# Two 64-row gate matmuls per column group in a hybrid decoder step on eight cores

## The chip, the cores and the metric

The kernel runs on all eight cores of one Trainium2 chip, the same program on each, with no exchange between cores. The time of a run is the device time of the slowest core in microseconds. The kernel before took 464.62 us in the median of three runs (463.59 to 490.78). The execution that was profiled took 464.64 us; its slowest core, core 7, has a span of 462.6 us from its first to its last instruction, and all times in rows below are microseconds from the start of that span.

## The reference, cut to what matters

One layer of a decoder trunk: an RMS norm, one input projection, two branches side by side (a gated delta network, "GDN", and an RG-LRU), an output projection and a SwiGLU feed-forward part. The change touches the gates of the RG-LRU branch alone. After a causal convolution its 512 features are eight blocks of 64, and each block has two 64 by 64 weights:

```
xb = x.reshape(B, T, RG_BLOCKS, RG_BW)                                  # 8 blocks of 64
gate_r = sigmoid(einsum("bthi,hij->bthj", xb, w_a).reshape(B, T, D_RG) + b_a)
gate_i = sigmoid(einsum("bthi,hij->bthj", xb, w_i).reshape(B, T, D_RG) + b_i)
a = exp(-RG_C * gate_r * softplus(-lam));  u = sqrt(1 - a*a) * (gate_i * x)
h = scan of (a, u) over time
```

## The kernel before, in words

Features lie on partitions, 128 at a time, and time lies along the free axis. Each core takes 1024 prompt positions and its 8 sample positions; with three history columns between them the convolved row has WC = 1035 columns. So the RG-LRU branch is four "x tiles" (j = 0 to 3), each of two 64-feature blocks on partitions 0 to 63 and 64 to 127.

**Gates.** `rg_w[:, j, q, :]` is a 128 by 128 weight, block diagonal (64 by 64 blocks of the r gate for q = 0, of the i gate for q = 1). The 1035 columns go in three groups, `GATE_GROUPS`, of 346, 346 and 343. For each group n and each q, `rg_gate(j, n, q)` issues one f32 matmul (line 693) of `rg_w` and the convolved row `rb_xc` into one PSUM bank, and ScalarE's `gate_tanh(j, n)` (line 1087) takes the bank with one tanh per q, with a per-partition bias, into `rb_r` or `rb_i`. That is six matmuls and six tanh per x tile, 24 of each in all. A sigmoid is a tanh here, with the constants folded in.

**Banks and waits.** A bank is used again for a later group, so the matmul of group n waits for a tanh of group n-1: `rg_tanh` counts finished tanh, six per tile. `rg_gate` waits for count 1+q at n = 1 and 4+q at n = 2; at n = 2 both q use one bank. The gates of tiles 0 to 2 are issued inside the projection of a later weight tile (`GATES_BESIDE`: u = 4, 7, 9). That projection has three column groups of eight steps f, each step three matmuls (`contract`, lines 136 to 138), and its groups 1 and 2 need banks that the gates used: they wait for `rg_tanh` 3 and 6. Group 0 of the gates is issued at step 1 of the first column group, group 1 at step 5, and the two matmuls of group 2 at steps 1 and 5 of the second column group. Tile 3 is different: all its six gates share bank 6, each waits for the tanh of the one before, and they stand one by one between the steps t = 2 and t = 3 of the chunk recurrence (`GATES_IN`).

**Order on ScalarE.** It is written out by hand. In the first x tile: tanh of group 0, `first_tap(3)`, tanh of groups 1 and 2, `high_part(6)`, then the whole-row functions of `gate_decay` (tanh, exp, square root, with table loads between). In the second: `square_keys(4)`, tanh of groups 0 and 1, `exp_decay(5)`, `first_tap(6)`, `square_keys(5)`, tanh of group 2, `exp_decay(6)`, `gate_decay`. `exp_decay` and `square_keys` belong to a pipeline over chunks c of 128 positions: TensorE transposes keys (line 671), ScalarE squares them, GpSimd makes `kscale`, VectorE's `weigh` (line 1380) scales the products, GpSimd builds the next decay row, TensorE sums it (line 661), ScalarE takes its exponential, and the next `turn_stat` on TensorE waits for that exponential. In the recurrence, `last_tanh` stands ahead of `copy_z` (line 1219) and of `take` (line 1210), which the next TensorE steps read.

**VectorE and GpSimd.** VectorE's `recur(j)` reads `rb_r` and `rb_i` once all six tanh of a tile are done, ending in a scan (line 1413). After chunk 8 VectorE runs `eliminations` (lines 435, 438), one small dependent operation after another.

Of the kernel before, what the change touches and what calls it, by code (L numbers as in the profile page):

```python
# [16 lines left out]
ACT = mybir.ActivationFunctionType  # L17
# [2 lines left out]

CORES = 8
P = 128
D = 1024
KT = D // P
SEQ = 1024
LS = 8
T = SEQ + LS
NC = SEQ // P
MT = NC + 1
R = 4  # L30
H = 4
FF = 2816
FT = FF // P
EPS = 1e-6
BANK = 512
# [4 lines left out]
W = HIST + SEQ + HIST + LS  # L40
WC = W - HIST
S0 = SEQ + HIST
GATE_GROUPS = [(0, 346), (346, 346), (692, 343)]
OWN0 = SEQ - P
NO = P + LS
NQ = NO + HIST + 1
Q0 = T - NQ
WQ = P + HIST + HIST + LS
BL = 32
# [91 lines left out]
def build(nc, i, o, scratch):  # L141

    A = Plan(nc, (nc.sbuf_base + 31) // 32 * 32)
    psum = nc.alloc_psum_tensor("psum", [P, 8, BANK], F32)
# [6 lines left out]
    rg_par = A("rg_par", [P, 4, R])  # L151
    rg_calc = A("rg_calc", [P, 4, R])
# [7 lines left out]
    alog = A("alog", [P, 2 * H])  # L160
    gnw, gscale = A("gnw", [P, 1]), A("gscale", [P, 1])
# [10 lines left out]
    acomp8, xt8 = A("acomp8", [H, LS, LS]), A("xt8", [H, LS, LS])  # L172
    junk = A("junk", [P, H, P])
    xtmp_low = junk[:, :, :].rearrange("p h m -> p (h m)")
    rg_w = A("rg_w", [P, R, 2, P])
    h_own = A("h_own", [P, R, NO])
    rs_b = A("rs_b", [P, T])
    xq = A("xq", [P, KT, NQ])
# [10 lines left out]
    rb_xc, rb_r, rb_i, rb_t = (A(f"rb_{n}", [P, WC]) for n in ("xc", "r", "i", "t"))  # L189
# [20 lines left out]
    for at, n in ((ring_at, 8), (ht_at, 8), (kv_at, 4), (kv_at + (4 * H * WC + 31) // 32 * 32, 4), (early_at, 4)):  # L210
        E = Plan(nc, at)
        plain += [E(f"plain{len(plain) + m}", [P, KT, P]) for m in range(n)]
    E = Plan(nc, ht_at + 8 * 4 * D)
    rest_at = E.at
# [54 lines left out]
    gate_mm, rg_tanh, rg_t, rg_sq, rg_vec, rg_fin = (  # L269
        S(n) for n in ("gate_mm", "rg_tanh", "rg_t", "rg_sq", "rg_vec", "rg_fin"))  # L270
# [11 lines left out]
        for n in ("masked", "q_tr", "sq_q", "eps_done", "qk_mm", "mq_done", "o1_mm", "o2_mm", "o_done", "osq_done",  # L282
# [28 lines left out]
    first_consts = ((expo[:, :], i["expo"]), (cst[:, :, :], i["cst"]))  # L311
    more_consts = ((gw_raw[:, :, :], i["w_gates"]), (rg_par[:, :, :], i["rg_par"]), (rg_h0[:, :], i["rg_h0"]),
                   (keep[:, :], i["keep"]), (hist[:, :, :], i["hist"]), (conv_w[:, :, :], i["conv_w"]),
                   (alog[:, :], i["alog"]), (gnw[:, :], i["gnw"]), (rg_w[:, :, :, :], i["rg_w"]))
    NFIRST, NMORE = 16 * len(first_consts), 16 * len(more_consts)

    def bank(b, n=P, m=BANK):
# [103 lines left out]
    def gate_bank(j, n, q):  # L421

        return 6 if j == R - 1 else 3 * (GATE_TILES[j] % 2) + (1 + q if n < 2 else 2)
# [24 lines left out]
    with nc.Block() as block:  # L448
# [119 lines left out]
        def _(eng):  # L568
# [113 lines left out]
            def rg_gate(j, n, q):  # L682

                a, m = GATE_GROUPS[n]
                if n == 0 and q == 0:
                    eng.wait_ge(conv, 3 * (U_X[j] + 1))
                if j == R - 1:
                    eng.wait_ge(rg_tanh, 6 * j + 2 * n + q)
                elif n == 1:
                    eng.wait_ge(rg_tanh, 6 * j + 1 + q)  # L690
                elif n == 2:
                    eng.wait_ge(rg_tanh, 6 * j + 4 + q)
                eng.matmul(psum[:, gate_bank(j, n, q), 0:m], rg_w[:, j, q, :], rb_xc[:, a:a + m],  # L693
                           start=True, stop=True).then_inc(gate_mm, 1)

            for u in range(2, NBIG):
                unit_ready(u)
                eng.wait_ge(evac_done, u - 1)
                for n in range(3):
                    at = 3 * u + n - PREP  # L700
                    for f in range(KT):
# [12 lines left out]
                        if u in GATES_BESIDE:  # L714
                            j = GATES_BESIDE[u]
# [279 lines left out]
        def _(eng):  # L995
# [81 lines left out]
            def gate_tanh(j, n, parts=(0, 1)):  # L1077

                a, m = GATE_GROUPS[n]
                if n == 0 and j and 0 in parts:  # L1080
                    eng.wait_ge(rg_fin, 4 * j)
                elif n == 0 and j == 0:
                    eng.wait_ge(prefix, 3)
                for q in parts:
                    row = (rb_r, rb_i)[q]
                    eng.wait_ge(gate_mm, 6 * j + 2 * n + q + 1)
                    eng.activation(row[:, a:a + m], psum[:, gate_bank(j, n, q), 0:m], ACT.Tanh, scale=0.5,
                                   bias=rg_calc[:, q, j:j + 1]).then_inc(rg_tanh, 1)

            def gate_decay(j, *parts):  # L1090

# [204 lines left out]
            for f in range(FT):  # L1296
                b = f % 2
# [667 lines left out]
def lay_out(v):  # L1965

    f = lambda n: np.asarray(v[n], np.float32)
    c = np.ascontiguousarray
    feat = lambda a: a.reshape(a.shape[:-1] + (-1, P))
    all_cores = {}  # L1970
# [11 lines left out]
    all_cores["w"] = units  # L1982
    all_cores["w_gates"] = c(w4[:, :, starts["z"] + hk:].transpose(1, 0, 2))
    all_cores["norms"] = c(np.stack([feat(a) for a in (f("norm1")[0], f("norm2")[0], f("final_norm"))]).transpose(2, 0, 1))
    all_cores["rg_par"] = c(np.stack([feat(f(n)[0]) for n in ("rg_conv_b", "rg_ba", "rg_bi", "rg_lambda")]).transpose(2, 0, 1))
    all_cores["conv_w"] = c(np.concatenate([feat(f("gdn_conv_w")[0]), feat(f("rg_conv_w")[0])], 1).transpose(2, 1, 0))
    all_cores["alog"] = c(np.broadcast_to(np.concatenate([f("gdn_A_log")[0], f("gdn_dt_bias")[0]]), (P, 2 * H)))
    rw = np.zeros((P, R, 2, P), np.float32)
    half = P // 2
    for q, n in enumerate(("rg_wa", "rg_wi")):  # L1990
        for b in range(2 * R):
            s = b % 2 * half
            rw[s:s + half, b // 2, q, s:s + half] = f(n)[0][b]
    all_cores["rg_w"] = rw
    all_cores["gnw"] = c(f("gdn_norm_w")[0][:, None])
    both = np.arange(P)[:, None] % (2 * H) == np.arange(2 * H)
# [2 lines left out]
    a, b = np.arange(P)[:, None], np.arange(P)[None, :]  # L1999
# [3 lines left out]
    for n in range(CORES):  # L2003
        i = dict(all_cores)
        rows = np.zeros((T, D), np.float32)
        rows[SEQ - P * (n + 1):SEQ] = f("x_prompt")[0, :P * (n + 1)]
# [39 lines left out]
```

## Time and profile before

| | before |
|---|---|
| median of three runs | 464.62 us |
| profiled execution | 464.64 us, span 462.6 us on the slowest core |
| TensorE busy | 425.5 us, 92% of the span, 3160 matmul records |
| VectorE busy | 245.2 us, 53% |
| ScalarE busy | 156.1 us, 34%, 323 instructions |
| GpSimd busy | 146.1 us, 32% |
| chain that ended last | TensorE 66%, VectorE 15%, "issue" 6%, ScalarE 5%, GpSimd 5%, DMA 2% |
| share of the chain at the gate matmuls (line 693) | 2.4% |

Busy time tells which engine is full; the chain tells which work, step by step, set the end. An engine's idle time off that chain costs nothing. In rows of the timeline, "x4" means four records merged into one row, and a bracket gives the engine's idle time ahead of it and what ended it. PE is TensorE's matmul side, PEld its weight loads, DVE VectorE, ACT ScalarE, POOL GpSimd, SP the queue that issues DMAs. A matmul's length includes the way through the array, so the distance from start to start tells what one costs in a stream.

### The profile page before, as it was taken

The page shows a single profiled execution, that of the slowest core. Times are in us where ns is not written, and L with a number is a line of the kernel's source. Part 1 is how long each engine was busy: PE and PEld are TensorE (multiplying, and loading weights), DVE is VectorE, ACT ScalarE, POOL GpSimd, SP SyncE. Part 2 cuts the span into 40 slices and gives each one's busy share as a digit, 9 for nine tenths or more (in the row PEclk, how much of TensorE's full clock was granted, in tenths as well). Part 3 has the DMA queues.
Part 4 walks back from the last instruction along what each step waited for, and adds up shares of the span by engine and source line. Part 5 has one row for each costly group of instructions (what it writes and reads, how often), then busy time and mean ns, then how long its engine had stood idle before and what let it go on. Part 6 is the DMA issues. An engine that isn't in the chain of part 4 may idle for free.

```text
span 462.6 us, 7978 instructions; the slowest of 8 cores (459.2 to 462.6 us)
## 1 busy us (share of the span) xinstructions
PE 425.5 (92%) x3160; PEld 402.2 (87%) x3160; DVE 245.2 (53%) x456; ACT 156.1 (34%) x323; POOL 146.1 (32%) x241
## 2 busy tenths in 40 slices
PE   0999999999899959996998999989999999999993
PEld 0997899988787949996997898889999999999993
DVE  1891762485626879999678788965121111110002
ACT  3861552783257325231321364222310000021110
POOL 1302568234843779882224323322000000000000
PEclk9999989999999979997998999989999999999997
DMA  7852011001020312224850594069998898900001
GB/s 194 263 183 92 0 47 47 25 22 52 6 64 0 64 46 94 91 92 155 211 204 1 151 280 170 3 238 349 301 309 317 272 305 282 287 26 0 1 1 48
DMA packets 29252, 61.23 MB, mean 132 GB/s; under 512 B 12448, under 2 KB 14752, under 8 KB 29216
## 3 DMA queue, kind: packets, MB, share of 16 engines
q1 hardware_dynamic: 29216, 60.73, 41.8%
q8 instruction: 25, 0.41, 0.4%
q14 instruction: 11, 0.09, 0.1%
HBM read 58.53 MB, written 2.19 MB: 131 GB/s over the span
## 4 chain that ended last, share of the span: by engine, by line
PE 66%; DVE 15%; issue 6%; ACT 5%; POOL 5%; DMA 2%; POOLq 0%; DVEq 0%; SPq 0%; ACTq 0%
PE psum L966 18%; PE psum L983 9%; PE psum L736 5%; PE psum L136 5%; PE psum L137 5%; PE psum L138 5%; DVE xt L438 3%; PE psum L873 3%; DVE xtmp L435 2%; PE psum L693 2%; PE psum L782 2%; PE psum L742 2%; PE psum L794 2%; PE psum L767 2%; DMA xs<-in_x_t 2%
## 5 line engine op out<-in xcount | busy, mean ns | idle before, releaser
L136 PE MATMUL psum<-ht,w_hi 128*128 128x344 f32 x288 | 102.9, 357 | 11.8 <-DVE w_lo L1324 11.8
L137 PE MATMUL psum<-ht,w_hi 128*128 128x344 f32 x288 | 94.1, 327 | 0.0
L138 PE MATMUL psum<-ht,w_lo 128*128 128x344 f32 x288 | 93.8, 326 | 0.0
L966 PE MATMUL psum<-hfs,plain 128*128 128x136 f32 x704 | 81.9, 279 | 0.0
L966 PEld LDWEIGHTS psum<-hfs,plain 128*128 128x128 f32 x704 | 81.7, 190 | 0.0
L136 PEld LDWEIGHTS psum<-ht,w_hi 128*128 128x128 f32 x288 | 56.0, 194 | 15.2 <-issue 13.9
L137 PEld LDWEIGHTS psum<-ht,w_hi 128*128 128x128 f32 x288 | 56.0, 195 | 3.3 <-issue 2.2
L138 PEld LDWEIGHTS psum<-ht,w_lo 128*128 128x128 f32 x288 | 55.9, 194 | 0.0
L1701 DVE TENSOR_TENSOR gu<-psum,rs_own 128x272 f32<-128x272 f32 x22 | 9.7, 442 | 63.4 <-PE psum L966 63.4
L983 PE MATMUL psum<-hh,plain 128*128 128x136 f32 x352 | 42.1, 279 | 0.0
L983 PEld LDWEIGHTS psum<-hh,plain 128*128 128x128 f32 x352 | 41.4, 190 | 0.0
L408 POOL TENSOR_TENSOR w_lo<-w_raw,w_hi 128x1024 fp32r<-128x1024 f32 x9 | 23.8, 2649 | 23.8 <-ACT w_hi L998 23.8
L1301 ACT ACTIVATE sg<-gu 128x136 f32<-128x136 f32 x22 | 7.0, 317 | 71.8 <-DVE gu L1701 71.8
L1677 DVE TENSOR_TENSOR xo<-xo,psum 128x136 f32<-128x136 f32 x16 | 4.7, 295 | 47.1 <-PE psum L983 39.2
L736 PE MATMUL psum<-xq,plain 128*128 128x140 f32 x192 | 26.3, 297 | 0.0
L445 POOL TENSOR_TENSOR uu<-cst,d_all 128x512 f32<-128x512 f32 x8 | 10.4, 1294 | 48.4 <-PE psum L767 48.4
L736 PEld LDWEIGHTS psum<-xq,plain 128*128 128x128 f32 x192 | 25.4, 204 | 0.0
L1358 DVE TENSOR_TENSOR raw<-psum,rs_b 128x344 f32<-128x344 f32 (+1 forms) x36 | 16.6, 502 | 14.8 <-PE psum L138 11.2
L693 PE MATMUL psum<-rb_xc,rg_w 128*128 128x346 f32 (+1 forms) x48 | 18.8, 497 | 5.1 <-DVE rb_xc L1369 5.1
L1369 DVE SCALAR_TENSOR_TENSOR rb_xc<-raw,conv_w,rb_xc 128x1035 f32<-128x1035 f32 x12 | 20.3, 1695 | 3.9 <-ACT rb_xc L1050 3.7
L1369 DVE SCALAR_TENSOR_TENSOR kk<-raw,conv_w,kk 128x1035 f32<-128x1035 f32 x12 | 16.8, 1402 | 10.3 <-ACT kk L1053 10.0
L1380 DVE SCALAR_TENSOR_TENSOR uu<-psum,kscale,eg 128x128 f32<-128x128 f32 x32 | 9.0, 344 | 21.8 <-POOL kscale L1819 12.7
(247 smaller groups left out, 721.3 us busy)
## 6 DMA issues: line engine op xcount, KB each, us to landing
plain<-in_w SPq DMA_DIRECT2D x86, 512.0 KB, 6.5
w_raw<-in_w SPq DMA_DIRECT2D x10, 512.0 KB, 4.0
xs<-in_x_t SPq DMA_DIRECT2D x8, 516.0 KB, 7.6
w_raw<-in_w SPq DMA_DIRECT2D x2, 384.0 KB, 9.1
xo<-in_x_t SPq DMA_DIRECT2D x1, 544.0 KB, 10.4
out_y<-hf SPq DMA_DIRECT2D x2, 272.0 KB, 2.7
rg_w<-in_rg_w SPq DMA_DIRECT2D x1, 512.0 KB, 5.4
scratch_a<-uu SPq DMA_DIRECT2D x32, 16.0 KB
```

The source lines that it names most:

```text
L136: pe.matmul(out, w_hi, x_hi, start=start, stop=False)
L137: pe.matmul(out, w_hi, x_lo, start=False, stop=False)
L138: return pe.matmul(out, w_lo, x_hi, start=False, stop=stop)
L408: eng.tensor_tensor(w_lo, w_raw, f32(w_hi), ALU.subtract).then_inc(lo_done[way(u)], 1)
L438: eng.tensor_tensor(x[:, r0:r1, j + 1:], x[:, r0:r1, j + 1:], part, ALU.subtract).then_inc(sem, 1)
L693: eng.matmul(psum[:, gate_bank(j, n, q), 0:m], rg_w[:, j, q, :], rb_xc[:, a:a + m], start=True, stop=True).then_inc(gate_mm, 1)
L736: mm = eng.matmul(small_bank(u), plain[home(u)][:, f, :], xq[:, f, :], start=f == 0, stop=f == KT - 1)
L873: mm = eng.matmul(bank(b, P, NO), plain[home(u)][:, f, :], mixs[f], start=f == 0, stop=f == KT - 1)
L966: mm = eng.matmul(bank(2 * (f % 2) + q, P, NO), plain[home(u)][:, d, :], hfs[:, d, :], start=d == 0, stop=d == KT - 1)
L983: mm = eng.matmul(bank(4 + d % 2, P, NO), plain[home(u)][:, n % KT, :], hh[:, f, :], start=f == 0, stop=f == FT - 1)
L1358: eng.tensor_tensor(row[:, HIST + a:HIST + e], big_bank(u, n)[:, 0:e - a], rs_b[:, a:e], ALU.mult)
L1369: eng.scalar_tensor_tensor(out=dst, in0=raw[u % 2][:, q:q + WC], scalar=taps(u, q), in1=dst, op0=ALU.mult, op1=ALU.add).then_inc(conv, 1)
```

## The change

One weight per x tile instead of two, still 128 by 128. Rows 0 to 63 (the even block) hold its r block in columns 0 to 63 and its i block in columns 64 to 127; rows 64 to 127 (the odd block) hold i in columns 0 to 63 and r in columns 64 to 127. A gate matmul now has 64 rows: q = 0 reads partitions 0 to 63 of weight and row, q = 1 partitions 64 to 127, and each writes all 128 partitions of its bank. So a bank holds r of its block on that block's own partitions and i on the other half. Two tanh over 64 partitions take one bank: one straight into `rb_r`, one from the other half into `rb_i`, which moves 64 partitions. The second alone counts up `rg_tanh`, so all counts stay. The column groups become 512, 512 and 11. The bias of the i gate is stored with its halves exchanged. `rg_w` shrinks from 512 KB to 256 KB.

```diff
-GATE_GROUPS = [(0, 346), (346, 346), (692, 343)]
+GATE_GROUPS = [(0, BANK), (BANK, BANK), (2 * BANK, WC - 2 * BANK)]
...
-    rg_w = A("rg_w", [P, R, 2, P])
+    rg_w = A("rg_w", [P, R, P])
...
-                eng.matmul(psum[:, gate_bank(j, n, q), 0:m], rg_w[:, j, q, :], rb_xc[:, a:a + m],
+                half = slice(q * HALF, (q + 1) * HALF)
+                eng.matmul(psum[:, gate_bank(j, n, q), 0:m], rg_w[half, j, :], rb_xc[half, a:a + m],
                            start=True, stop=True).then_inc(gate_mm, 1)
...
                 for q in parts:
-                    row = (rb_r, rb_i)[q]
+                    own, other = slice(q * HALF, (q + 1) * HALF), slice((1 - q) * HALF, (2 - q) * HALF)
                     eng.wait_ge(gate_mm, 6 * j + 2 * n + q + 1)
-                    eng.activation(row[:, a:a + m], psum[:, gate_bank(j, n, q), 0:m], ACT.Tanh, scale=0.5,
-                                   bias=rg_calc[:, q, j:j + 1]).then_inc(rg_tanh, 1)
+                    eng.activation(rb_r[own, a:a + m], psum[own, gate_bank(j, n, q), 0:m], ACT.Tanh, scale=0.5,
+                                   bias=rg_calc[own, 0, j:j + 1])
+                    eng.activation(rb_i[own, a:a + m], psum[other, gate_bank(j, n, q), 0:m], ACT.Tanh, scale=0.5,
+                                   bias=rg_calc[other, 1, j:j + 1]).then_inc(rg_tanh, 1)
...
-    rw = np.zeros((P, R, 2, P), np.float32)
-    half = P // 2
+    rw = np.zeros((P, R, P), np.float32)
     for q, n in enumerate(("rg_wa", "rg_wi")):
         for b in range(2 * R):
-            s = b % 2 * half
-            rw[s:s + half, b // 2, q, s:s + half] = f(n)[0][b]
+            s, out = b % 2 * HALF, (b + q) % 2 * HALF
+            rw[s:s + HALF, b // 2, out:out + HALF] = f(n)[0][b]
```

## Rows read from the trace of the kernel before

**Rows 1.** Busy us by stretch: span, PE, PEld, DVE, ACT, POOL, clock, DMA share, GB/s.
```profile
75.00:90.00 15.00, 15.00 (x87) 13.77 (x86) 5.41 (x7) 8.29 (x11) 7.53 (x11) 1.00 0.10 37
125.00:145.00 20.00, 19.55 (x111) 16.65 (x112) 8.71 (x19) 10.34 (x28) 9.01 (x16) 1.00 0.16 37
190.00:215.00 25.00, 20.66 (x130) 20.38 (x130) 23.32 (x58) 5.52 (x5) 17.39 (x34) 0.94 0.33 124
250.00:270.00 20.00, 20.00 (x173) 17.78 (x173) 14.06 (x33) 7.88 (x19) 7.57 (x23) 1.00 0.49 142
```

**Rows 2.** Chain of waits in order of time: start us, us, what.
```profile
85.33 0.55 ACT rb_i L1087
...
134.15 0.86 PE psum L661 x2
...
253.72 0.58 PE psum L693 x2
254.30 0.89 PE psum L817 x8
```

**Rows 3.** Line view of the gate matmuls: count, ns min/median/max, first and last start, forms.
```profile
L693 PE MATMUL psum<-rb_xc,rg_w x48: 449/454/947, 76.0 to 265.6; 128*128 128x346 f32 x32, 128*128 128x343 f32 x16
```

**Rows 4.** Timeline of ScalarE, two sizes: start us, us, engine, line, operation, shapes.
```profile
41.63 0.45 ACT L1033 ACTIVATE gt<-psum 16x344 f32<-16x344 f32 x1 [10.08 <-PE psum L604]
...
45.03 0.60 ACT L1039 ACTIVATE rs_b<-psum 128x512 f32<-128x512 f32 x1 [0.44 <-PE psum L622]
```

**Rows 5.** Timeline of TensorE around matmuls of 16 and of 8 rows.
```profile
54.85 1.97 PEld L634 LDWEIGHTS psum<-expo,gt 16*128 16x128 f32 x18 [0.21 <-issue]
...
154.64 0.32 PE L137 MATMUL psum<-ht,w_hi 128*128 128x344 f32 x1
154.80 0.32 PE L138 MATMUL psum<-ht,w_lo 128*128 128x344 f32 x1
155.05 0.22 PE L663 MATMUL psum<-es,cst 8*8 8x32 f32 x2
...
155.46 0.32 PE L137 MATMUL psum<-ht,w_hi 128*128 128x344 f32 x1
```

**Rows 6.** Timeline of the first x tile.
```profile
79.84 1.16 ACT L1053 ACTIVATE kk<-raw,conv_w 128x1035 f32<-128x1035 f32 x1 [1.96 <-POOL raw L1730]
...
80.90 0.53 ACT L1087 ACTIVATE rb_r<-psum,rg_calc 128x346 f32<-128x346 f32 x1
...
81.33 0.54 ACT L1087 ACTIVATE rb_i<-psum,rg_calc 128x346 f32<-128x346 f32 x1
...
82.09 0.74 PE L693 MATMUL psum<-rb_xc,rg_w 128*128 128x343 f32 x2
```

**Rows 7.** Timeline of the second x tile.
```profile
132.36 1.32 PE L693 MATMUL psum<-rb_xc,rg_w 128*128 128x346 f32 x4
...
135.05 0.60 ACT L1062 ACTIVATE eg<-psum 128x512 f32<-128x512 f32 x1 [0.78 <-PE psum L661]
...
135.79 0.60 PE L671 MATMUL psum<-cst,kk 128*128 128x128 f32 x4
```

**Rows 8.** Timeline of VectorE and TensorE after the third x tile.
```profile
189.38 1.34 DVE L1358 TENSOR_TENSOR raw<-psum,rs_b 128x344 f32<-128x344 f32 x3
...
213.99 1.12 PE L742 MATMUL psum<-cst,kk 128*128 128x128 f32 x4 [4.34 <-DVE raw L1360]
```

**Rows 9.** Timeline of the fourth x tile, in the recurrence.
```profile
248.47 1.30 PE L693 MATMUL psum<-rb_xc,rg_w 128*128 128x346 f32 x2
...
250.77 0.66 ACT L1219 ACTIVATE z_new<-psum 128x256 f32<-128x256 f32 x2 [0.34 <-PE psum L806]
...
255.03 0.76 PE L693 MATMUL psum<-rb_xc,rg_w 128*128 128x346 f32 x2
```

**Rows 10.** Timeline around the arrival of the gate weights.
```profile
31.30 0.26 ACT L1029 ACTIVATE gw<-gw_raw 128x64 fp32r<-128x64 f32 x1 [0.18 <-DMA rg_w<-in_rg_w]
...
38.92 0.33 PE L601 MATMUL psum<-ht,gw 128*16 128x344 f32 x1
```

More of the change, by code:

```diff
@@ L22 @@
 P = 128
+HALF = P // 2
 D = 1024
@@ L313, in build @@
                    (keep[:, :], i["keep"]), (hist[:, :, :], i["hist"]), (conv_w[:, :, :], i["conv_w"]),
-                   (alog[:, :], i["alog"]), (gnw[:, :], i["gnw"]), (rg_w[:, :, :, :], i["rg_w"]))
+                   (alog[:, :], i["alog"]), (gnw[:, :], i["gnw"]), (rg_w[:, :, :], i["rg_w"]))
     NFIRST, NMORE = 16 * len(first_consts), 16 * len(more_consts)
@@ L1984, in lay_out @@
     all_cores["norms"] = c(np.stack([feat(a) for a in (f("norm1")[0], f("norm2")[0], f("final_norm"))]).transpose(2, 0, 1))
-    all_cores["rg_par"] = c(np.stack([feat(f(n)[0]) for n in ("rg_conv_b", "rg_ba", "rg_bi", "rg_lambda")]).transpose(2, 0, 1))
+    par = [feat(f(n)[0]) for n in ("rg_conv_b", "rg_ba", "rg_bi", "rg_lambda")]
+    par[2] = np.roll(par[2], HALF, 1)
+    all_cores["rg_par"] = c(np.stack(par).transpose(2, 0, 1))
     all_cores["conv_w"] = c(np.concatenate([feat(f("gdn_conv_w")[0]), feat(f("rg_conv_w")[0])], 1).transpose(2, 1, 0))
     all_cores["alog"] = c(np.broadcast_to(np.concatenate([f("gdn_A_log")[0], f("gdn_dt_bias")[0]]), (P, 2 * H)))
-    rw = np.zeros((P, R, 2, P), np.float32)
-    half = P // 2
+    rw = np.zeros((P, R, P), np.float32)
     for q, n in enumerate(("rg_wa", "rg_wi")):
         for b in range(2 * R):
-            s = b % 2 * half
-            rw[s:s + half, b // 2, q, s:s + half] = f(n)[0][b]
+            s, out = b % 2 * HALF, (b + q) % 2 * HALF
+            rw[s:s + HALF, b // 2, out:out + HALF] = f(n)[0][b]
     all_cores["rg_w"] = rw
```

## The prediction

> **What bounds the kernel now.** I read the page first (TensorE busy 92% of the span), then busy time by stretch, the chain of waits, and the timeline around each x tile. By stretch [rows 1], TensorE is full around the first tile (15.00 of 15 us) and the fourth (20.00 of 20), nearly full around the second (19.55 of 20), while after the third VectorE is the full one (23.32 of 25, TensorE 20.66). ScalarE is busy for 8 to 10 us in the first two stretches. The reader should not stop at "TensorE is the bound, so fewer matmul cycles help": the chain [rows 2] passes through the last tanh of the first tile (85.33), and through gate matmuls in the fourth (253.72). In both places ScalarE and TensorE wait for each other, because banks are reused.
>
> **Prices.** Line 693 has 48 matmul records for 24 calls [rows 3]: each f32 matmul is two records, each with its own weight load. Two records of 346 columns cost 0.58 us, two of 512 columns (line 661) 0.86 [rows 2]. For 11 columns no row has a price; the weight loads bound it, 1.97 us for 18, 0.11 each [rows 5], so 0.22 a matmul.
>
> *Side by side.* The order on TensorE is first and second record of q = 0, then of q = 1. Records of one matmul use the same rows of the array, so I let only the second of q = 0 run beside the first of q = 1: a pair of 512 columns costs three records, 3 x 0.43 = 1.29 us. No row shows two at once, so the bounds are 0.86 (everything beside) and 1.72 (nothing); the middle follows from the record order. Before, a pair was 1.16.
>
> *Changing the shape.* Matmuls of few rows pay at their edges here: line 138 starts at 154.80 and would hand over at 154.96 (steps of 0.16); the next line 137 starts at 155.46, so the projection resumed at 155.30 [rows 5]. That is 0.34 us for two tiny 8-row matmuls, which by their weight loads take at most 0.22. The price of going in and out lies between 0.12 and 0.42 (twice the 0.21 idle ahead of the 16-row loads); I take 0.25, as the 8-row row stands inside the same projection. The Trainium skill, "TensorEngine Tiling (Array Packing)", section Key Properties, states that a change of the tiling mode drains the engine, which speaks against this change; the trace agrees, with that 0.34. Without any drain the sum below would be 466.3 instead of 468.9.
>
> *ScalarE.* A copy of 344 columns on 16 partitions takes 0.45 us, one of 512 on 128 partitions 0.60 [rows 4]: the price goes by columns, so 64 partitions cost as much as 128. From the tanh of 0.54 [rows 6] one of 512 columns is 0.54 + 0.15 = 0.69; successive ones start 0.10 before the end of the last (80.90 + 0.53 against 81.33), so 0.60 each in a row. One of 11 columns is 0.24, 0.15 in a row. A tile's tanh go from 6 x 0.44 = 2.6 us to 8 x 0.60 + 4 x 0.15 = 5.4: plus 2.8 a tile, 11 us in all. No row shows a tanh that writes other partitions than it reads; I take no extra (as by columns) and bound it by twice the length.
>
> **The sum, tile by tile.**
>
> *First tile, plus 0.9.* ScalarE is held by the first tap, 79.84 to 81.00, whose start is set by GpSimd [rows 6]. Group 1's tanh start at 80.90; four of them now end at 80.90 + 2.4 + 0.1 = 83.4, and the first group-2 matmul, at 82.09 before, needs all four. TensorE itself would arrive at 82.09 + 2 x (1.29 + 0.25 - 1.16) = 82.85, so ScalarE decides: about 83.45, plus 1.35. The two small groups then cost 0.22 + 0.25 = 0.47 instead of 0.58: minus 0.22. TensorE leaves about 1.1 late; the last tanh, with two short instructions for one of 0.55, ends about 0.85 late. Behind it on ScalarE stand `high_part(6)`, `gate_decay` and `first_tap(4)`, and VectorE's convolution and scan wait for those: 0.9 on the path.
>
> *Second tile, plus 0.85.* Group 0 costs 0.38 more, so group 1 starts at 132.36 + 0.38 = 132.74 [rows 7]; its banks are ready at 133.72 and 134.15. Four tanh run to 136.3, and `exp_decay(5)` starts at 136.2 instead of 135.05. The transposes of line 671, at 135.79 before, wait for it until 136.85 (TensorE would be there at 136.55): plus 1.05, less 0.22 for the small groups. `exp_decay(6)` and `gate_decay` follow.
>
> *Third tile, nothing.* VectorE takes all three column groups at 189.38 without a wait in between, and TensorE later waits 4.34 us for VectorE [rows 8]. The cover is the chain of eliminations; the tile's extra on TensorE is some 4 x 0.25 - 0.5 = 0.5, and ScalarE's 2.8 ends well ahead of `recur(2)`. With the cover gone it would be about 1.
>
> *Fourth tile, plus 2.55.* One bank, each gate behind the tanh of the one before, so nothing runs side by side. Four gates: 4 x (0.86 - 0.58 + 0.25) = 2.1; two small: 2 x (0.47 - 0.58) = -0.2. The first runs slow (1.30 against 0.76 for the same two records [rows 9]), so its longer rows count 0.3 more. The wait grows: between the gate at 253.72 and the next at 255.03 stand 0.89 us of `state_change` [rows 2, 9], under which one tanh fitted; two take 1.35 with the hand-over, less 0.89 + 0.12 for half a shape change: 0.35. `copy_z` (250.77) starts almost 1 us later, but TensorE needs it only at 254.30.
>
> *At no cost.* The 256 KB less: `gw` waits only 0.18 us for these weights, and TensorE reads it 7 us later, at 38.92 [rows 10]. The bias halves are exchanged before launch.
>
> Sum: 0.9 + 0.85 + 0 + 2.55 = 4.3. The profiled execution took 464.64 us, practically the median of 464.62: **468.9 us**, 0.9% slower, inside the 2% that a measurement of this kernel can tell from no change. Its own range, by drains of 0.12 to 0.42: 467 to 471.
>
> **Rivals.**
>
> *Nothing runs side by side.* Then a pair is 1.72 + 0.25. First tile: TensorE arrives at 83.7, 1.6 late, less 0.22: 1.4. Second: 2 x 0.81 - 0.22 = 1.4. Fourth unchanged, 2.55: **470.0**. For it: no row shows any overlap, and both pairs of group 1 wait for separate tanh. This is also the case in which the change does not do what its name says.
>
> *Whole pairs beside each other, no drain.* First tile: the wait for ScalarE stays (1.35), the small gates save 2 x 0.36: plus 0.65. Second: the pairs save 0.3 each, `exp_decay(5)` still starts 0.35 late, the small gates save 0.72: minus 0.45. Fourth: 4 x 0.28 - 0.72 + 0.3 + 0.45 = 1.15 (rounded). Sum 1.35: **466.0**, not to be told from before. If tanh were hidden in tiles 1 and 2 as well, each would gain 3.48 - 2.16 = 1.3: 463.2. It decides if a pair takes under 1 us; the 0.34 of rows 5 speaks against it. The Trainium skill, "TensorE: Matmul & The Clock Gate", Part 3, The mechanism, has matmuls on different row groups start about 4 ns apart and overlap; no run so far shows it, and by it alone a pair is 0.86 and the time the 466.0 of this rival.
>
> *Moving halves is dear.* If a tanh into the other half takes twice as long, 1.4 us, ScalarE decides everywhere: tiles 1 and 2 gain two such on the path, 2.3 each; the third 1.0; the fourth 2.55 + 1.5: sum about 9.7, **474**, over 2% slower. It decides from some 1.3 us for such a tanh. ScalarE's idle half in 125 to 145 [rows 1] speaks against it.
>
> **How the numbers follow.** Forecast 0.5, nothing beside 0.25, whole pairs 0.12, dear halves 0.08, something else 0.05. The range 464.0 to 473.5 takes in the first three with the bounds of the drain, and leaves out the dear halves and gains beyond 0.1%. Over 2% slower (above 473.9): 0.09. Over 2% faster (below 455.3): 0.02, as all gate matmuls together are 24 x 0.58 = 14 us and the new ones need half of it at least. Within 2%: 0.89.
>
> **What would show it.** Records of q = 1 that start while the second record of q = 0 runs show the overlap; a start to start of 1.29 from group 0 to the next projection step, plus the edges, its size. Idle PEld ahead of line 693 and after it shows the shape change. In tile 1 the first group-2 gate should start 1.3 us later than before against `first_tap(3)`; in tile 2 `exp_decay(5)` should come straight after a tanh with no idle; the tanh should be 0.69 and 0.24 long, whichever half they write. The stretch from 250 to 270 should grow by some 2.5 us, and TensorE's wait of 4.34 us should stay about as long. The forecast is wrong if the chunk pipeline behind the first tile absorbs the late starts, or if the fourth tile's gates cost less than 2 us.

## The result: 1.5% slower, and the profile after

The changed kernel takes 1.0149 times as long as the one before, with a 95% interval of 1.0119 to 1.0179. The profiled execution took 471.28 us against 464.64. Some runs of either kernel were disturbed by a slower state of the chip (the changed kernel's six span 470.17 to 518.15 us); the ratio leaves them out.

The page says little by itself. Its first line gives busy time per engine, its fourth part the shares of the chain that ended last:

```profile
PE 431.1 (92%) x3160; PEld 399.4 (85%) x3160; DVE 245.4 (52%) x456; ACT 169.7 (36%) x347; POOL 146.8 (31%) x241
...
PE 64%; DVE 15%; ACT 8%; issue 6%; POOL 5%; DMA 1%; POOLq 0%; DVEq 0%; SPq 0%; ACTq 0%
```

ScalarE has 24 instructions and 13.6 us more than before, and its share of the chain went from 5% to 8%; TensorE has as many records as before. The cores say more (span and mean granted clock of three of them):

```profile
core 0: 463.9 us, clock 0.983
...
core 2: 469.2 us, clock 0.970
...
core 7: 465.3 us, clock 0.980
```

Seven cores end between 463.8 and 465.3 us, core 2 alone at 469.2. The median core went from 460.3 to 464.6: plus 4.3, the sum that was forecast. That belongs to this one execution: in the two others that the ratio uses, the median core ended at 466.2 and 465.5. The time, however, is that of the slowest core. Core 2 ends 4.6 us behind the median; before, the slowest core was 2.3 behind. So there are two questions: whether the 4.3 is made of the forecast parts, and what core 2 does.

**Where the time went.** I took the time between the same instructions on each core. "Tile 1" and "tile 2" run from a tile's first gate record to the end of its scan; "middle" from the first `small_tile` matmul (near 212 us) to the first gate of tile 4; "tile 4" from its first to its last gate record; "tail" from the end of its scan to the first output product. In every other stretch the medians of the two kernels differ by 0.4 us or less.

| us | before, all cores | after, six cores | after, core 7 | after, core 2 |
|---|---|---|---|---|
| tile 1 | 30.92 to 31.23 | 32.44 to 32.51 | 32.50 | 32.44 |
| tile 2 | 33.86 to 33.91 | 35.08 to 35.11 | 35.09 | 35.10 |
| middle | 33.31 to 33.58 | 32.18 to 32.20 | 33.34 | 33.54 |
| tile 4 | 16.64 to 17.22 | 19.84 to 19.85 | 19.85 | 23.44 |
| tail | 12.03 to 12.10 | 11.99 to 12.05 | 12.05 | 12.09 |

Tile 1 lost 1.5, tile 2 1.2, tile 4 2.6 to 3.2; the middle won 1.2 back on six cores. Core 2 loses another 3.6 in tile 4 and wins nothing in the middle.

**TensorE in tile 1.** This is its timeline on core 2 (start, length, line, shapes; "x2" are two records in one row, a bracket is idle time and what ended it):

```profile
73.87 0.32 PE L139 MATMUL psum<-ht,w_lo 128*128 128x344 f32 x1
74.12 0.70 PE L695 MATMUL psum<-rb_xc,rg_w 64*128 64x512 f32 x2
...
74.66 0.60 PE L695 MATMUL psum<-rb_xc,rg_w 64*128 64x512 f32 x2
...
77.27 2.04 PE L695 MATMUL psum<-rb_xc,rg_w 64*128 64x512 f32 x4
...
82.03 0.28 PE L695 MATMUL psum<-rb_xc,rg_w 64*128 64x11 f32 x1 [0.66 <-ACT rb_i L1091]
```

In the first group both matmuls run side by side: two records in the 0.70 us from 74.12, the other two in the 0.60 us from 74.66. The overlap is whole, better than the half that I had forecast, but each step costs 0.53 (74.12 to 74.66) where a 512-column record in a stream cost 0.43. The second group does not overlap: four records take 2.04 us. The weight loads of the same stretch say why:

```profile
74.12 0.30 PEld L695 LDWEIGHTS psum<-rb_xc,rg_w 64*128 64x128 f32 x4 [0.21 <-issue]
...
77.26 0.29 PEld L695 LDWEIGHTS psum<-rb_xc,rg_w 64*128 64x128 f32 x2 [0.21 <-issue]
78.18 0.29 PEld L695 LDWEIGHTS psum<-rb_xc,rg_w 64*128 64x128 f32 x2 [0.62 <-ACT rb_i L1091]
```

The second matmul of group 1 waits at 78.18 for its own bank, that is for a tanh. I read the 0.21 ahead of the first load as the change of shape, since it is as large as the one ahead of the 16-row loads [rows 5].

**ScalarE in tile 1**, same core:

```profile
75.34 0.69 ACT L1089 ACTIVATE rb_r<-psum,rg_calc 64x512 f32<-64x512 f32 x1 [6.75 <-PE psum L695]
76.04 0.69 ACT L1091 ACTIVATE rb_i<-psum,rg_calc 64x512 f32<-64x512 f32 x1
76.75 0.68 ACT L1089 ACTIVATE rb_r<-psum,rg_calc 64x512 f32<-64x512 f32 x1
77.45 0.68 ACT L1091 ACTIVATE rb_i<-psum,rg_calc 64x512 f32<-64x512 f32 x1
78.15 1.16 ACT L1055 ACTIVATE kk<-raw,conv_w 128x1035 f32<-128x1035 f32 x1
79.22 0.67 ACT L1089 ACTIVATE rb_r<-psum,rg_calc 64x512 f32<-64x512 f32 x1
...
81.30 0.68 ACT L1091 ACTIVATE rb_i<-psum,rg_calc 64x512 f32<-64x512 f32 x1
82.46 0.27 ACT L1089 ACTIVATE rb_r<-psum,rg_calc 64x11 f32<-64x11 f32 x1 [0.48 <-PE psum L695]
```

The tanh are as long as forecast, 0.69, whether they move a half or not (L1091 moves, L1089 does not). But they follow each other at 0.70 us; before, one started 0.10 ahead of the end of the last [rows 6]. And `first_tap(3)` (line 1055) had 1.96 us of idle time ahead of it [rows 6], ended by GpSimd; now it has none and starts when ScalarE comes free.

**The granted clock of three cores.** Busy time by stretch (span, PE, PEld, DVE, ACT, POOL, then PEclk, the share of full clock that TensorE was granted): cores 0, 2 and 7 of the changed kernel, in the middle and in tile 4.

```profile
212.00:246.00 34.00, 28.48 (x251) 27.21 (x252) 27.82 (x51) 10.12 (x15) 8.32 (x12) 1.00 0.66 194
246.00:273.00 27.00, 26.09 (x205) 21.37 (x204) 18.34 (x42) 13.41 (x27) 10.54 (x24) 1.00 0.56 168
...
212.00:246.00 34.00, 29.31 (x244) 28.24 (x244) 27.56 (x52) 9.85 (x14) 8.33 (x12) 0.95 0.72 194
246.00:273.00 27.00, 26.09 (x163) 20.94 (x164) 15.21 (x33) 9.17 (x20) 8.50 (x22) 0.81 0.50 150
...
212.00:246.00 34.00, 29.77 (x248) 28.63 (x248) 27.71 (x50) 9.86 (x14) 8.32 (x12) 0.94 0.70 194
246.00:273.00 27.00, 26.09 (x195) 21.37 (x193) 17.36 (x41) 12.21 (x26) 9.03 (x23) 0.95 0.52 159
```

Core 0 has the full clock, 2.4 GHz, in both. Core 2 falls to 1.2 GHz twice, and the second time for 10.2 us, from 246.3 on, into tile 4. In the kernel before, all eight cores are at 0.90 to 0.93 in the first of these stretches. So part of what the change costs and saves is clock.

### The profile page after: what moved, and what is told of

It is laid out like the page before. It is cut to its first block, busy times and chain, and to the rows that moved or that the text cites. A ratio compares the mean times of both kernels' runs of the same rounds, so it can differ in the third digit from the quotient of the medians.

```text
span 469.2 us, 8002 instructions; the slowest of 8 cores (463.8 to 469.2 us)
## 1 busy us (share of the span) xinstructions
PE 431.1 (92%) x3160; PEld 399.4 (85%) x3160; DVE 245.4 (52%) x456; ACT 169.7 (36%) x347; POOL 146.8 (31%) x241
## 4 chain that ended last, share of the span: by engine, by line
PE 64%; DVE 15%; ACT 8%; issue 6%; POOL 5%; DMA 1%; POOLq 0%; DVEq 0%; SPq 0%; ACTq 0%
PE psum L968 17%; PE psum L985 9%; PE psum L738 5%; PE psum L137 4%; PE psum L138 4%; PE psum L139 4%; DVE xt L439 3%; PE psum L875 3%; DVE xtmp L436 2%; PE psum L784 2%; PE psum L695 2%; PE psum L744 2%; PE psum L769 2%; PE psum L796 2%; POOL w_lo L409 1%
## 5 line engine op out<-in xcount | busy, mean ns | idle before, releaser
L137 PE MATMUL psum<-ht,w_hi 128*128 128x344 f32 x288 | 100.2, 348 | 11.0 <-DVE w_lo L1328 11.0
L138 PE MATMUL psum<-ht,w_hi 128*128 128x344 f32 x288 | 93.4, 324 | 0.0
L695 PE MATMUL psum<-rb_xc,rg_w 64*128 64x512 f32 (+1 forms) x48 | 18.3, 578 | 7.0 <-DVE rb_xc L1373 5.1
L1089 ACT ACTIVATE rb_r<-psum,rg_calc 64x512 f32<-64x512 f32 (+1 forms) x24 | 13.0, 542 | 30.3 <-PE psum L695 30.1
L1373 DVE SCALAR_TENSOR_TENSOR kk<-raw,conv_w,kk 128x1035 f32<-128x1035 f32 x12 | 16.8, 1401 | 10.5 <-ACT kk L1055 10.2
```

The lines of the kernel that those rows point to most:

```text
L137: pe.matmul(out, w_hi, x_hi, start=start, stop=False)
L138: pe.matmul(out, w_hi, x_lo, start=False, stop=False)
L695: eng.matmul(psum[:, gate_bank(j, n, q), 0:m], rg_w[half, j, :], rb_xc[half, a:a + m], start=True, stop=True).then_inc(gate_mm, 1)
L1373: eng.scalar_tensor_tensor(out=dst, in0=raw[u % 2][:, q:q + WC], scalar=taps(u, q), in1=dst, op0=ALU.mult, op1=ALU.add).then_inc(conv, 1)
```

## The experiments

Three theories stood against each other. **S**: ScalarE's doubled tanh set the loss, since what follows on ScalarE and the next gates wait for them. **P**: TensorE's 64-row matmuls set it, by the change of shape and by pairs that do not run side by side. **C**: the granted clock sets the part that only some cores lose or gain. All ratios are to the kernel before, run on the same chip; "median core" is that of the profiled execution, 460.3 for the kernel before. It moves by about 1 us between executions of one kernel (462.0 to 463.2 in e_split), so the lengths of the stages weigh more.

**e_grp: only the groups change.** Full 128-row matmuls, one tanh per matmul, as before.

```diff
-GATE_GROUPS = [(0, 346), (346, 346), (692, 343)]
+GATE_GROUPS = [(0, BANK), (BANK, BANK), (2 * BANK, WC - 2 * BANK)]
```

> The kernel before with the column groups 512, 512 and 11 alone; 128-row matmuls, one tanh per bank. Both theories: near before. TensorE's six gates of a tile take 4 x 0.86 + 2 x 0.22 = 3.9 us instead of 3.5, the tanh 4 x 0.69 + 2 x 0.24 = 3.2 instead of 3.3. Median core plus 0 to 1.5 us, ratio 1.000 to 1.003. If the new groups are themselves the cost, plus 3 us or more.

Measured: 1.0042 (1.0025 to 1.0059), median core 461.3. Tile 1 takes 30.93, tile 2 34.30, tile 4 17.2 to 17.9. The median core is inside the expected range, the ratio above its 1.003. ScalarE's timeline in tile 1 gives the step of tanh over 128 partitions:

```profile
80.84 0.67 ACT L1087 ACTIVATE rb_r<-psum,rg_calc 128x512 f32<-128x512 f32 x1
81.41 0.68 ACT L1087 ACTIVATE rb_i<-psum,rg_calc 128x512 f32<-128x512 f32 x1
```

0.57 from start to start: the 0.60 of the forecast is about right for full height.

**e_split: the groups, and two half-height tanh that stay on their own partitions.** Matmuls as before.

```diff
+                    lo, hi = slice(0, P // 2), slice(P // 2, P)
-                    eng.activation(row[:, a:a + m], psum[:, gate_bank(j, n, q), 0:m], ...).then_inc(rg_tanh, 1)
+                    eng.activation(row[lo, a:a + m], psum[lo, gate_bank(j, n, q), 0:m], ...)
+                    eng.activation(row[hi, a:a + m], psum[hi, gate_bank(j, n, q), 0:m], ...).then_inc(rg_tanh, 1)
```

> Groups 512, 512, 11 and two tanh of 64 partitions per bank, each on its own half, nothing moved; matmuls of 128 rows. Theory S (the doubled tanh on ScalarE is what holds the tiles): the first tile's and the second's stretches grow by 1.2 us or more, the fourth's by 2 or more, median core plus 4 to 6 us, as the changed kernel. Theory P (the 64-row matmuls and their edges are the cost): median core plus 0 to 1.5 us, as with the groups alone. The tanh should follow each other at 0.60 us if the 0.70 of the changed kernel comes from moving halves, at 0.70 if it comes from the half height.

Measured: 1.0101 (1.0063 to 1.0138), median core 463.2. Tile 1 takes 32.22 on five cores and 32.46 on three, tile 2 35.02, tile 4 18.54 on six and 18.9 and 19.1 on two. Its tanh:

```profile
75.43 0.68 ACT L1088 ACTIVATE rb_r<-psum,rg_calc 64x512 f32<-64x512 f32 x1 [6.56 <-PE psum L693]
76.13 0.69 ACT L1090 ACTIVATE rb_r<-psum,rg_calc 64x512 f32<-64x512 f32 x1
76.84 0.68 ACT L1088 ACTIVATE rb_i<-psum,rg_calc 64x512 f32<-64x512 f32 x1
```

Again 0.70 from start to start, with nothing moved. The split into halves alone makes the step, and doubling the tanh alone gives 1.29 of the 1.5 us of tile 1 (32.22 against 30.93 in e_grp). The median core, plus 2.9, lies between the two forecasts: tile 1 grew as S had it, tile 2 (plus 1.1) and tile 4 (plus 1.3 to 1.9) by less.

**e_pad: the change with zero-padded weights of 128 rows.** The halves are moved as in the change; only the shape of the matmuls is undone.

```diff
-                half = slice(q * HALF, (q + 1) * HALF)
-                eng.matmul(psum[:, gate_bank(j, n, q), 0:m], rg_w[half, j, :], rb_xc[half, a:a + m],
+                eng.matmul(psum[:, gate_bank(j, n, q), 0:m], rg_w[:, j, q, :], rb_xc[:, a:a + m],
...
-            rw[s:s + HALF, b // 2, out:out + HALF] = f(n)[0][b]
+            rw[s:s + HALF, b // 2, b % 2, out:out + HALF] = f(n)[0][b]
```

> The changed kernel with its weights padded with zeros to 128 rows, so that the matmuls run in the full shape, one after the other; halves moved as in the change. Theory S: median core plus 4 to 6 us over before, as e_split, since moving is free. Theory P: plus 0 to 1.5 us. If moving halves is dear: over e_split by 1 us or more. Against the changed kernel it gives what 64 rows are worth: a pair of 512 columns should take 1.72 us instead of 1.26 with the edges.

Measured: 1.0078 (1.0045 to 1.0111), median core 462.8. Tile 1 takes 32.08, tile 2 34.86, tile 4 18.54 on all cores. The median core, plus 2.5, is again between the forecasts. Against e_split, moving a half costs nothing. Against the change, the 64 rows cost 0.37 in tile 1, 0.23 in tile 2 and 1.31 in tile 4: P holds in tile 4, and hardly in the first two.

**e_one: the change with one full-height tanh per bank.** It mixes r and i on half the partitions; the work on TensorE is that of the change.

```diff
+                    row = (rb_r, rb_i)[q]
-                    eng.activation(rb_r[own, a:a + m], psum[own, gate_bank(j, n, q), 0:m], ...)
-                    eng.activation(rb_i[own, a:a + m], psum[other, gate_bank(j, n, q), 0:m], ...).then_inc(rg_tanh, 1)
+                    eng.activation(row[:, a:a + m], psum[:, gate_bank(j, n, q), 0:m], ...).then_inc(rg_tanh, 1)
```

> The changed kernel with one tanh of 128 partitions per bank as before, so r and i are mixed up in rb_r and rb_i (the values are not the reference's; the work of the rest is the same). Theory S: the delay goes, median core within 1 us of before or below, as two matmuls run at once (first tile minus 0.2 to plus 0.5). Theory P: stays near the changed kernel, plus 3 us or more.

Measured: 1.0130 (1.0096 to 1.0164), median core 465.1. By its ratio, and by its median core of plus 4.8, it looks nearly as bad as the change, as P had it. By stage it is another kernel: tile 1 takes 30.41, half a microsecond less than before, tile 2 33.86, the same. So there the 64 rows gain where ScalarE lets them, and S is shown for tiles 1 and 2. The loss is in tile 4: 18.73 on the one core that kept its clock, 20.8 to 22.4 on the seven that were at 1.2 GHz from 242 to 246 us on. A ratio alone would have refuted S.

The stages of these kernels side by side, in us; tile 4 is that of cores whose clock is up in it:

| kernel | columns of a group | tanh per bank | rows of a gate matmul | tile 1 | tile 2 | tile 4 |
|---|---|---|---|---|---|---|
| before | 346 | 1 | 128 | 30.95 | 33.88 | 16.56 (old tile 4 in e_t3 and e_t123) |
| e_grp | 512 | 1 | 128 | 30.93 | 34.30 | 17.18 |
| e_split | 512 | 2 | 128 | 32.22 | 35.02 | 18.54 |
| e_pad | 512 | 2, one moves | 128 | 32.08 | 34.86 | 18.54 |
| the change | 512 | 2, one moves | 64 | 32.45 | 35.09 | 19.85 |
| e_one | 512 | 1 | 64 | 30.41 | 33.86 | 18.73 |

The doubled tanh cost 1.3, 0.7 and 1.4 us in the three tiles (e_split less e_grp). With one tanh the 64 rows win 0.5 and 0.4 in tiles 1 and 2 (e_one less e_grp); with two they lose 0.4 and 0.2 there. In tile 4 they lose 1.3 to 1.6 either way.

**e_t3, e_t4, e_t123: the change in some of the tiles only.** The groups and the weights of the old form are kept for the others.

```diff
+NEW = (2,)              # e_t4: (3,), e_t123: (0, 1, 2)
-                a, m = GATE_GROUPS[n]
+                a, m = (GATE_GROUPS if j in NEW else OLD_GROUPS)[n]
...
+                half, part = (slice(q * HALF, (q + 1) * HALF), 0) if j in NEW else (slice(0, P), q)
...
```

> Only the third tile in the new form (groups of 512, 512 and 11, two matmuls of 64 rows, two halves of tanh); tiles one, two and four stay as before. Theory C (the third tile's longer gate and tanh shorten TensorE's wait ahead of line 744, so that the granted clock no longer falls near 212 us): the stage from the first small tile to tile four's first gate falls from 33.4 to 32.2 us on most cores, tiles one, two and four keep 30.95, 33.9 and 16.6 to 17.2, the median core's span is 459.1 and the ratio 0.997. Rival, the third tile is beside the path and the gain came from elsewhere: that stage stays at 33.4, ratio 1.000. Rival, the low clock merely moves later: the stage falls and tile four grows by as much, ratio 1.000 to 1.003.

Measured for e_t3: 0.9994 (0.9977 to 1.0011), median core 459.6. TensorE's wait near 212 us (ahead of line 744 in the change) fell to 2.7 to 3.0 us on all cores, but the middle became shorter on two of eight (32.1 and 32.3; the others 33.1 to 33.4, each with a fall of the clock near 242). All eight still fell to 1.2 GHz near 212, which C had excluded. So that theory missed: a wait of 2.7 to 3.0 us in place of 3.4 to 5.0 does not by itself keep the clock up.

> Only the fourth tile in the new form. Theory S and P together: tile four's gates take 19.8 us from first to last instead of 16.6 to 17.2, +2.7 to +3.2, where the clock stays up, and the rest nothing: median core 463.2, ratio 1.006 to 1.007. Theory C adds: with the low clock near 212 still there as before, and one more from 242 to 246, the low stretch goes on into the fourth tile on many cores (20.9 to 23.4 us from first to last gate): +4 to +6.5, median core 464.5 to 467, ratio 1.010 to 1.014. If only tiles one and two were dear: 1.000 to 1.002.

Measured for e_t4: 1.0141 (1.0121 to 1.0162), from two runs, median core 466.7. One tile out of four costs as much as the whole change, as C had it: tile 4 takes 19.85 where the clock is up (cores 1, 6, 7) and 21.9 to 23.3 on the other five. Their stretch from 246 to 258 us, cores 0 and 1:

```profile
246.00:258.00 12.00, 12.00 (x52) 9.43 (x51) 5.99 (x11) 2.09 (x5) 5.98 (x20) 0.61 0.00 1
...
246.00:258.00 12.00, 11.09 (x85) 8.72 (x84) 6.66 (x16) 6.04 (x12) 5.02 (x20) 1.00 0.21 65
```

52 records against 85 in the same 12 us, though core 0 is also 3.2 us behind core 1 in the program there.

> Tiles one to three in the new form, the fourth as before. Theories S and C: tile one +1.5, tile two +1.2, the stage after the first small tile -1.2, tile four 0: median core +1.5, 461.8, ratio 1.003 to 1.005, and no core with near 10 us at the low clock after 242. Rival, that the loss in the first two tiles was itself partly clock: ratio 1.000 to 1.002. Rival, that the fourth tile was slow for what the first three did: 1.010 or more.

Measured for e_t123: 1.0058 (1.0037 to 1.0079), median core 462.05. Tile 1 takes 32.45, tile 2 35.07, tile 4 16.56 to 17.3, the middle 32.1 to 32.3 on four cores and 33.2 to 33.4 on four. The stages are those forecast, and the ratio is just above its 1.005; only half of the cores have the gain of the middle, and no core is long at the low clock in tile 4.

**e_pairwait: let the second pair start together.** The change, with both matmuls of group 1 waiting for the same tanh.

```diff
-                    eng.wait_ge(rg_tanh, 6 * j + 1 + q)
+                    eng.wait_ge(rg_tanh, 6 * j + 2)
```

> The change, with both matmuls of the second group waiting for both tanh of the first group's halves of the bank pair, so that they can start together. Theory S (ScalarE's tanh of 0.70 us each set the end in tiles one and two): the second pair takes about 1.3 us in place of 2.2 but starts 0.9 later, and the tanh come no earlier: tiles one and two keep 32.45 and 35.1 within 0.3, tile four 19.85 within 0.4, ratio against the kernel before 1.013 to 1.017, as the change has. Theory P (TensorE's gates one behind the other set the end): tiles one and two 0.5 to 0.9 shorter each, tile four 0.9 shorter, ratio 1.008 to 1.011.

Measured: 1.0155 (1.0133 to 1.0176), median core 466.2. The pair does run side by side now, in 1.13 us instead of 2.04 (core 1):

```profile
77.88 1.13 PE L695 MATMUL psum<-rb_xc,rg_w 64*128 64x512 f32 x4 [0.84 <-ACT rb_i L1091]
```

and tile 1 takes 32.60, tile 2 35.10, tile 4 19.85 on all cores but one. The ratio and the stages are those of S. But the pair is 0.9 us shorter only because it starts later: from the first gate of tile 1 it ends after 5.19 us, in the change after 5.18. So the run shows that winning the overlap back gains nothing in tiles 1 and 2, where a tanh sets when the pair ends. How little P weighs there is read from e_pad. The gates of tile 4 have a wait of their own, which this edit leaves as it was.

**e_fill, e_fill2 (before) and e_afill, e_afill2 (after): spare matmuls in TensorE's wait near 212 us.** Four of 512 columns before, three after; nothing reads them.

```diff
+            eng.wait_ge(u_done, MT)
+            for _ in range(4):
+                eng.matmul(bank(7), ident, cst[:, 0:4, :].rearrange("p n m -> p (n m)"), start=True, stop=True)
             turn_keys(1)
```

> The kernel before, with four spare 512-column float32 matmuls into a free bank in TensorE's wait ahead of line 742 (3.4 to 4.9 us idle), their result unused. Theory C: the granted clock no longer falls near 212 us, so the stage from the first small tile to tile four's first gate falls from 33.4 to 32.2 us, and the fourth tile keeps 16.6 to 17.2; median core 459.1, ratio 0.996 to 0.998. Rival, the low clock there is free, because other engines set the time: ratio 1.000. Rival, the spare matmuls run past the end of the wait and delay what follows: 1.001 to 1.004.

> The change, with three spare 512-column float32 matmuls in TensorE's wait ahead of line 744 (2.9 us idle), their result unused. Theory C (the slowest core's extra time is the low clock that begins near 215 and 246 us and reaches into the fourth tile): no core keeps a low clock there, the fourth tile's gates take 19.85 on all eight, the slowest core ends near 465 to 466, ratio against the kernel before 1.007 to 1.010 in place of 1.015. Rival, the slowest core is late for another reason (the first transfers, the exchange between cores): the ratio stays at 1.013 to 1.017 with the clock up.

Measured: 0.9976 (0.9948 to 1.0003) and 1.0106 (1.0046 to 1.0166). On that chip the granted clock was 0.82 to 0.88 from 330 to 430 us (1.00 in the change and before it on the first chip), and the last stage took 162 to 169 us for 149.7, so both intervals are wide. In e_afill seven cores took 19.8 to 20.0 in tile 4; core 3 fell to 1.2 GHz at 245.7 us all the same, took 22.09 and ended last. Both kernels ran again on another chip.

> The kernel before with four spare matmuls ahead of line 742, once more on the same ground. The trace of e_fill had no core at the low clock at 212 us and still three of eight at it at 242 us, where the stage after the first small tile took 33.2 to 33.5; on the others it took 32.1 to 32.6. By that, -1.2 us on five cores of eight and less on the slowest: ratio 0.997 to 0.999. Rival, no gain: 0.9995 or more.

Measured: 0.9986 (0.9972 to 1.0001), median core 459.6. TensorE's wait, 3.4 to 5.0 us before, shrank to 1.4 or less; no core was at 1.2 GHz near 212, one of eight near 242. The middle takes 32.1 on seven cores and 33.2 on that one. Yet the time hardly fell. The granted clock of a later stretch shows where part of the gain went (296 to 310 us; cores 0, 3 and 7):

```profile
296.00:310.00 14.00, 12.04 (x94) 10.97 (x93) 9.38 (x25) 3.52 (x15) 2.79 (x9) 0.88 0.76 286
...
296.00:310.00 14.00, 12.68 (x86) 11.43 (x87) 7.84 (x25) 3.52 (x15) 2.38 (x7) 0.76 0.72 250
...
296.00:310.00 14.00, 13.43 (x119) 12.30 (x120) 9.15 (x28) 3.53 (x15) 4.26 (x7) 1.00 0.84 283
```

Before, all eight cores are at 0.88 there and the tail takes 12.1. Four cores of e_fill2 are at 0.76 and take 13.61; two are at 1.00 and take 10.45. So four of the cores that won 1.2 us in the middle gave 1.5 back in the tail. The gain over the kernel before is too small to be measured here.

> The change with three spare matmuls ahead of line 744, once more, since e_afill ran on a chip on which the last stage (first output product to the end) took 162 to 168 us in place of 149.7, which leaves its ratio too wide. Where that stage takes 149.7: theory C, the fourth tile's gates take 19.85 us on all or nearly all cores, median core 464.6 as the change, slowest core 466, ratio 1.008 to 1.011 against the change's 1.0149. Rival, the spare work does not reach the slowest core's time: 1.013 to 1.017.

Measured: 1.0146 (1.0107 to 1.0184), median core 465.3, slowest 468.4. This expectation missed. Seven cores have tile 4 at 19.85 and end at 463.9 to 466.0, with the clock up; core 6 falls near 246 all the same, takes 22.08 in tile 4 and sets the time. That the slowest core is the one with the low clock in tile 4 is seen here, in the change (core 2), in e_pairwait (core 0) and in e_t4; that the wait near 212 brings it about is not. A late start counts as well: core 5 of e_pairwait ends at 469.7, last but one, with tile 4 at 19.84, since its first gate comes at 77.6 us, that of the others at 73.4 to 75.6.

## Why the prediction was right, and where its steps missed

The time is in the range, the sign and the size class are as forecast, and the median core of the profiled execution moved by the sum of 4.3. That equality is luck: tiles 1, 2 and 4 lost 5.3 to 5.9 us, and the 1.2 that the middle won back stood in no term. The slowest core moved by 6.6, to 471.28 us of device time, just above the sum's own range of 467 to 471; and the parts do not agree one by one.

*Side by side: missed in form.* I had half an overlap at 1.29 us a pair. The first pair overlaps wholly, at 2 x 0.53; the second not at all, since its second matmul waits for a tanh. From the end of the projection step before (73.87 + 0.16) to the next step, edges included, the first pair costs 1.26 us, against 1.16 for a pair before and a forecast of 1.29 + 0.25. e_pairwait shows that this term decides nothing in tiles 1 and 2. The starts of one step lie 6 to 7 ns apart in the trace. The Trainium skill ("TensorE: Matmul & The Clock Gate", Part 3, The mechanism) has about 4 ns and an overlap; the trace agrees on the overlap, with 6 to 7 ns.

*Tanh over half the partitions: length right, step wrong.* The 0.60 came from rows of 128 partitions; the step is 0.70. Four in a row therefore take 2.8 instead of 2.5 us. `first_tap(3)` is also held by ScalarE, which the forecast excluded: it starts 4.03 us after the first gate (78.15 - 74.12), before 3.84. The first group-2 gate comes 7.91 us after the first gate, before 6.1 [rows 3, 6]: plus 1.8, forecast 1.35. The missing 0.45 is about the 0.2 of the tap and the 0.3 of the steps, and it is most of the difference by which tile 1 lost 1.5 for 0.9. In tile 2 the mechanism came as written, `exp_decay(5)` straight behind the tanh on core 2:

```profile
135.43 0.68 ACT L1091 ACTIVATE rb_i<-psum,rg_calc 64x512 f32<-64x512 f32 x1
136.13 0.60 ACT L1064 ACTIVATE eg<-psum 128x512 f32<-128x512 f32 x1
```

with four steps of 0.70 for 0.60: 1.2 for 0.85.

*Moving a half costs nothing: right*, by e_pad against e_split.

*The third tile, and the wait of 4.34 us that should stay: missed.* The wait ahead of line 744 fell to 2.9 us on all cores. This is the row of core 0:

```profile
214.50 0.66 PE L744 MATMUL psum<-cst,kk 128*128 128x128 f32 x4 [2.89 <-DVE raw L1364]
```

and on the six cores that kept their clock the middle lost 1.2 us. I had counted the tile as covered and never asked what TensorE's idle time does to its clock, though [rows 1] show 0.94 there. That the shorter wait is the reason is not shown: e_t3 has the same 2.9 us, and all its cores fell to 1.2 GHz near 212. With 1.4 us or less (e_fill2, e_afill2) none did.

*The fourth tile: 2.6 to 3.2 for 2.55, with other parts.* The change on core 0, whose clock is up:

```profile
246.15 1.10 PE L769 MATMUL psum<-d,uu 128*128 128x96 f32 x8
247.19 1.12 PE L695 MATMUL psum<-rb_xc,rg_w 64*128 64x512 f32 x2
248.24 1.16 PE L808 MATMUL psum<-rhs,uu 128*128 128x128 f32 x8
249.23 0.60 PE L744 MATMUL psum<-cst,vv 128*128 128x128 f32 x4
...
254.96 1.12 PE L695 MATMUL psum<-rb_xc,rg_w 64*128 64x512 f32 x2 [0.38 <-ACT rb_i L1091]
...
259.26 1.10 PE L769 MATMUL psum<-d,uu 128*128 128x96 f32 x8 [0.53 <-ACT uu L1214]
```

the same steps of e_pad (core 1), whose gates have 128 rows,

```profile
245.98 1.10 PE L768 MATMUL psum<-d,uu 128*128 128x96 f32 x8
246.92 1.05 PE L694 MATMUL psum<-rb_xc,rg_w 128*128 128x512 f32 x2
247.81 1.05 PE L807 MATMUL psum<-rhs,uu 128*128 128x128 f32 x8
248.70 0.60 PE L743 MATMUL psum<-cst,vv 128*128 128x128 f32 x4
```

and of e_t3 (core 7), whose fourth tile is the old one:

```profile
252.90 1.10 PE L771 MATMUL psum<-d,uu 128*128 128x96 f32 x8
253.84 0.77 PE L697 MATMUL psum<-rb_xc,rg_w 128*128 128x346 f32 x2
254.45 1.05 PE L810 MATMUL psum<-rhs,uu 128*128 128x128 f32 x8
```

From line 769 to line 808 the old gate takes 1.55, e_pad's 1.83, the change's 2.09: 0.28 for the columns, as forecast, and 0.26 for the shape. The step behind it pays 0.10 more (248.24 to 249.23, 0.99 for 0.89). Of the change's extra, 0.10 lies ahead of the gate, 0.16 in it and 0.10 behind it. So the shape costs about 0.36 a gate, inside the bounds of 0.12 to 0.42 and above the 0.25 I took. In this tile, where every gate stands alone, no overlap pays for it. The Trainium skill ("TensorEngine Tiling (Array Packing)", Key Properties) states that a change of the tiling mode drains TensorE; the trace agrees, with the 0.10 on either side of the gate. Where TensorE then waits for ScalarE, the edge is hidden; over the tile the shape costs 1.3 (19.85 against 18.54), forecast 1.5. What I undersized is the wait: I had 0.35 behind `state_change`, and there are two, 0.38 for the tanh and 0.53 for `uu` (line 1214). `take`, which copies `uu` for TensorE's next step, stands behind the tanh on ScalarE (core 0):

```profile
256.73 0.38 ACT L1214 ACTIVATE uu<-psum 64x256 f32<-64x256 f32 x1 [1.48 <-PE psum L784]
257.01 0.67 ACT L1089 ACTIVATE rb_r<-psum,rg_calc 64x512 f32<-64x512 f32 x1
257.69 0.68 ACT L1091 ACTIVATE rb_i<-psum,rg_calc 64x512 f32<-64x512 f32 x1
258.40 0.43 ACT L1208 ACTIVATE z_own<-z_own 128x272 f32<-128x272 f32 x1
258.85 0.27 ACT L1214 ACTIVATE uu<-psum 32x128 f32<-32x128 f32 x1
```

The kernel's order has both `copy_z` and `take` behind a tanh; I followed only `copy_z`. With 128 rows the two waits are there as well (0.57 and 0.53 in e_pad), so they are ScalarE's. In all, the table of stages gives 0.6 for the groups (forecast 0.4), 1.4 for the doubled tanh (forecast 0.35, as the wait) and 1.3 for the shape: the wait for ScalarE is the term of this tile that was sized worst. The forecast's 0.3 for a slow first gate came from a core at 1.2 GHz [rows 9] and is absent where the clock is up.

*The slowest core: not foreseen.* No term stood for a core that runs tile 4 at 1.2 GHz; it makes 469.2 out of some 464.5. What brings the fall about stays open: in the five microseconds before it, from 240 to 245, TensorE is as idle on core 0, which keeps its clock (3.38 us busy), as on core 2, which does not (3.37).

Of the rivals, "nothing side by side" (470.0) is nearest in time, by another path: one pair of two does overlap, and in tiles 1 and 2 the time hangs on ScalarE. "Whole pairs beside each other" has its overlap, and fails by the edges in tile 4 and by ScalarE. "Moving halves is dear" is refuted by e_pad.

## What to carry to other kernels

Splitting an instruction by partitions doubles its cost when the price goes by columns, and a step between such instructions has to be taken from rows of the same height. Saving array rows is worth nothing where the consumer of the bank sets the pace: ask first which engine empties it and who queues behind it there. When each core's time matters, compare all cores between the same instructions, since a median core may confirm a sum while one core at the low clock sets the time.

## What the runs showed of the hardware that was not expected

- Tanh over 64 partitions do not overlap as those over 128 do: 0.70 us apart at 0.68 to 0.69 long, against 0.57 for 0.67 to 0.68 (e_grp). Height is not the whole reason: on core 0 of the change the 64-partition copy at 256.73 is overlapped by 0.10 by the tanh at 257.01, on partitions 0 to 63; the same copy at 267.93, 0.38 long, is not by the tanh at 268.33, on partitions 64 to 127. The Trainium skill, "ScalarE: Activation LUTs", section What ACT_TABLE_LOAD costs, has instructions in a row overlap by about 93 ns; the tanh over 128 partitions agree, with their 0.10, those over 64 in a row do not, whether halves move or not. Why, no run here shows.
- Two f32 matmuls of 64 rows on the two halves of the array run wholly side by side, with 0.53 us per 512-column record instead of 0.43. One that runs alone has the same 0.53 (the first gate of tile 4 on core 0 of the change, from 247.19).
- A gain of clock in one stretch can be followed by a loss in a later one. In e_fill2 TensorE had full clock near 242 us on seven cores, and four of these had 0.76 instead of 0.88 in the tail, at 13.6 instead of 12.1 us; whether the one brings about the other is not shown.
